# A stick-breaking attention: the kept share written over the scores in PSUM

## The edit

ScalarE makes the plain sigmoid first, waits until it is done, and then writes the kept share over the scores in PSUM. VectorE's scan reads the kept share there and writes its result to the SBUF tile as before. TensorE's waits for a free score bank, in `z`, in `project` and in `memory_steps`, are now on the scan instead of the sigmoid.

```diff
                         z = banks(2 * r)[:, 0:n]
-                        act.activation(keep[par][r][:, 0:n], z, ACT.Sigmoid, scale=-1.0).then_inc(keep_ready, 1)
                         act.activation(sig[par][r][:, ROW[r] - n:ROW[r] - 1], z[:, 0:n - 1], ACT.Sigmoid).then_inc(sig_ready, 1)
+                        act.wait_ge(sig_ready, row + 1)
+                        act.activation(z, z, ACT.Sigmoid, scale=-1.0).then_inc(keep_ready, 1)
...
                         dve.wait_ge(keep_ready, row + 1)
-                        k = keep[par][r][:, 0:n][:, ::-1]
-                        dve.tensor_tensor_scan(k, k, ones[:, width - n:width][:, ::-1], 0.0, ALU.mult, ALU.add
+                        k, out_ = banks(2 * r)[:, 0:n][:, ::-1], keep[par][r][:, 0:n][:, ::-1]
+                        dve.tensor_tensor_scan(out_, k, ones[:, width - n:width][:, ::-1], 0.0, ALU.mult, ALU.add
                                                ).then_inc(scanned, 1)
...
                         if not first:
-                            pe.wait_ge(sig_ready, row - 1)
+                            pe.wait_ge(scanned, row - 1)
...
                                     if piece == 3 or not start:
-                                        pe.wait_ge(sig_ready, free)
+                                        pe.wait_ge(scanned, free)
...
                                 else:
-                                    pe.wait_ge(sig_ready, free + (ROWS // 2 - 1))
+                                    pe.wait_ge(scanned, free + (ROWS // 2 - 1))
...
                                 if p in (1, 2):
-                                    pe.wait_ge(sig_ready, (KB - 1) * ROWS + 6 + (3 - p))
+                                    pe.wait_ge(scanned, (KB - 1) * ROWS + 6 + (3 - p))
                                 elif p in (10, 11):
-                                    pe.wait_ge(sig_ready, (KB - 1) * ROWS + 14 + (12 - p))
+                                    pe.wait_ge(scanned, (KB - 1) * ROWS + 14 + (12 - p))
```

## The computation

```python
z = jnp.einsum("bhqd,bhkd->bhqk", qb, kf) * scale
log_keep = jnp.where(mask, jax.nn.log_sigmoid(-z), 0.0)
later = lax.cumsum(log_keep, axis=3, reverse=True) - log_keep
log_a = jax.nn.log_sigmoid(z) + later
a = jnp.where(mask, jnp.exp(log_a), 0.0)
return jnp.einsum("bhqk,bhkd->bhqd", a, vf)
```

## The kernel as it stood

| | |
|---|---|
| median of 3 runs | 2619.14 us (2618.55 to 2621.78) |
| profiled execution, its time | 2626.81 us |
| profiled execution, its span | 2625.1 us |
| PE busy | 2547.0 us (97%) |
| DVE busy | 1804.9 us (69%) |
| ACT busy | 1210.2 us (46%) |
| POOL busy | 745.7 us (28%) |
| scans (L1920, 128 of them) | 204.5 us, from 1329.3 to 1845.2 us |
| products (L973, 128 of them) | 182.4 us |

### Its profile

The page is one execution under the profiler, slowest core; times in us unless marked ns, Lnnn a source line. Parts: engine busy times, 40 slices in busy tenths (PEclk is TensorE's granted clock), DMA queues, the critical chain, the costliest instruction groups (busy, mean ns, idle before and its releaser), DMA issues.

```text
span 2625.1 us, 34703 instructions
## 1 busy us (share of the span) xinstructions
PE 2547.0 (97%) x12264; PEld 2124.9 (81%) x12264; DVE 1804.9 (69%) x2243; ACT 1210.2 (46%) x2029; POOL 745.7 (28%) x537
## 2 busy tenths in 40 slices
PE   8899999999999999999999999997899999999999
PEld 7788887888888887887878888886788888887887
DVE  6576666167756667775678888887648765758667
ACT  6572333144434443335666666665323443434322
POOL 2513220102323223233024444443121322222322
PEclk9999999999999999999999999999899999999999
DMA  5411225213433446544111111112321352437634
GB/s 209 161 49 57 88 81 200 79 58 117 145 119 120 151 166 259 220 149 158 43 45 34 33 32 32 33 32 107 144 89 57 132 168 72 156 132 275 244 142 157
DMA packets 85922, 311.39 MB, mean 119 GB/s; under 512 B 10416, under 2 KB 10416, under 8 KB 73136
## 3 DMA queue, kind: packets, MB, share of 16 engines
q1 hardware_dynamic: 74304, 261.17, 28.1%
q0 software_dynamic: 11216, 42.47, 4.6%
q10 hardware_dynamic: 288, 6.29, 0.6%
HBM read 220.24 MB, written 89.65 MB: 118 GB/s over the span
## 4 chain that ended last, share of the span: by engine, by line
PE 82%; DVE 7%; issue 5%; DMA 2%; ACT 2%; POOL 1%; SPq 1%; DVEq 0%; ACTq 0%; POOLq 0%
PE ps L2361 25%; PE ps L2363 25%; PE ps L2362 25%; PE ps L2673 2%; DVE keep L1920 1%; PE ps L2622 1%; PE ps L2689 1%; PE ps L2690 1%; PE ps L2623 1%; DMA tile_lo<-d_tile 1%; POOL sig L973 1%; DVE tile_lo L2230 1%; DVE sk_lo L1950 1%; DVE w_lo L1602 1%; PE ps L2491 0%
## 5 line engine op out<-in xcount | busy, mean ns | idle before, releaser
L2361 PE MATMUL ps<-tile_hi,g_hi 128*128 128x512 f32 x1680 | 660.5, 393 | 7.7 <-DVE tile_lo L2230 5.2
L2363 PE MATMUL ps<-tile_hi,g_lo 128*128 128x512 f32 x1680 | 657.5, 391 | 0.0
L2362 PE MATMUL ps<-tile_lo,g_hi 128*128 128x512 f32 x1680 | 654.2, 389 | 0.0
L2361 PE MATMUL ps<-xg_hi,w_hi 128*128 128x512 f32 x1024 | 406.0, 396 | 4.5 <-DVE xg_lo L1790 3.3
L2363 PE MATMUL ps<-xg_hi,w_lo 128*128 128x512 f32 x1024 | 402.1, 393 | 0.0
L2362 PE MATMUL ps<-xg_lo,w_hi 128*128 128x512 f32 x1024 | 401.6, 392 | 0.0
L2361 PEld LDWEIGHTS ps<-tile_hi,g_hi 128*128 128x128 f32 x1680 | 315.8, 188 | 76.2 <-issue 6.1
L2363 PEld LDWEIGHTS ps<-tile_hi,g_lo 128*128 128x128 f32 x1680 | 315.7, 188 | 71.2
L2362 PEld LDWEIGHTS ps<-tile_lo,g_hi 128*128 128x128 f32 x1680 | 315.8, 188 | 68.7
L1500 ACT ACTIVATE g_hi<-quads 128x512 fp32r<-128x512 f32 x310 | 194.9, 629 | 355.9 <-PE ps L2363 326.5
L2159 DVE TENSOR_TENSOR g_lo<-quads,g_hi 128x512 fp32r<-128x512 f32 x310 | 283.5, 915 | 103.1 <-ACT g_hi L1500 99.0
(11 more groups left out here) (270 smaller groups left out, 4303.9 us busy)
## 6 DMA issues: line engine op xcount, KB each, us to landing
quads<-wpack SPq DMA_DIRECT2D x62, 1024.0 KB, 6.1
raw<-wpack SPq DMA_DIRECT2D x88, 512.0 KB, 3.2
d_split<-x SPq DMA_DIRECT2D x116, 256.0 KB, 6.3
tile_lo<-d_tile SPq DMA_DIRECT2D x30, 512.0 KB, 7.2
d_tile<-R SPq DMA_DIRECT2D x46, 256.0 KB, 6.4
d_tile<-x SPq DMA_DIRECT2D x46, 256.0 KB, 6.2
cquads<-wpack SPq DMA_DIRECT2D x10, 1024.0 KB, 4.9
tile_hi<-d_split SPq DMA_DIRECT2D x10, 1024.0 KB, 8.3
```

The lines of the kernel that those rows point to most:

```text
L2361: pe.matmul(out, whi, mhi, start=start, stop=False, skip_group_check=chained)
L2362: pe.matmul(out, whi, mlo, start=False, stop=False, skip_group_check=chained)
L2363: return pe.matmul(out, wlo, mhi, start=False, stop=stop, skip_group_check=chained)
```

## Timing with the edit

The edit hardly moved the run time (+0.26%).

The change makes the kernel a little slower: 2630.37 us (median of 7 runs, 2626.66 to 2632.01) beside 2621.49 us (7 runs, 2618.55 to 2625.69) for the kernel before on the same chips. The ratio is 1.0026, with a 95% interval of 1.0014 to 1.0037, so the loss is about 6.8 us (3.7 to 9.8).

A forecast was written before the change was run, and what follows sets the result against it. The prediction took TensorE, busy 63.36 of 65 us in the middle of the attention stage, as the bound. It added 2 us for seven pairs and 1 us for the last, +3 us, hence 2622 us, range 2613 to 2630.

The forecast's parts named there:

- the scan stood still beside GpSimd's product: Attention stage, VectorE: a scan reading PSUM no longer stands still beside GpSimd's product, saving about 4 us of VectorE a pair.
- the gain would bring little: Middle of the attention stage: TensorE bounds it, so the change can win under 1.7 us a pair, some 12 us over seven.
- New waits of VectorE for the kept share: Scans of 640- to 1024-key rows: waiting for both sigmoids, 0.3 to 1.03 us later, adds 6 us of waits a pair.
- the banks come free in time: Score banks, held until the scan ends: they should come free about 3 us before they are asked for.
- the size of the stall: Behind the 1024-key scan: aT_lo about 0.7 us late once in most pairs, partly won back; 0.3 us times seven, 2 us.
- The last pair, put at 1 us: Last pair: three or four scans lie open, each growing by about 1 us less what the product costs them; 1 us more.
- The way to the other side: Less VectorE lag ends TensorE's waits for aT_lo, about 1 us a pair, giving 2611 us; chance of faster 0.20.

## Review

### Why the prediction was right in its direction and short in its size

The main cause of the measured loss is the later start of the 1024-key scans. ScalarE now makes the plain sigmoid first, so the kept share of such a row is ready about 1.1 us later, and the product of that row, for which TensorE's next transposes wait, comes about half a microsecond too late once in every pair; in the six middle pairs the kernel falls back by 4.37 us in all, nearly all of it at this place. With the 1024-key rows alone put back to the old order and place, two of the 16 rows of a pair, the kernel took 2622.82 us beside 2623.89 for the kernel before (ratio 0.9998, 0.9988 to 1.0007), where the full change has 1.0026 (1.0014 to 1.0037).

Point by point:

- The forecast was 2622 us, 3 us over the 2619.14 it started from. Measured was 1.0026 times the kernel before, or 2625.9 us on that base, 6.8 us over it. I had given a time within 0.2% a chance of one half; it lies just beyond.
- That the scan stood still beside GpSimd's product, and that reading PSUM would free it, was right. The scans fell from 204.5 to 173.1 us, the 896-key scan from 2781 to 2024 ns and the 128-key scan from 1262 to 413 ns, which is 3.9 us of VectorE a pair against the 4 I had estimated. The Trainium skill's page "SBUF — State Buffer", section "Who interferes with whom", says that a VectorE instruction with two SBUF inputs contends with a GpSimd instruction that reads SBUF, and that one with at most one SBUF input, outside the two-port modes, doesn't; these numbers agree.
- That the gain would bring little was right for the reason given: VectorE's time wasn't what bound the stage. But it isn't nothing. With the order alone, the scan left in SBUF, the kernel took 2643.27 us (ratio 1.0081); against that, the scan from PSUM is worth about 0.55%, or 14 us. The trace of that kernel suggests why: its delayed scans also stood beside a product, and over three pairs TensorE waited 4.9 us for VectorE's low parts, where in the change it waited 2.3.
- New waits of VectorE for the kept share were put at 6 us a pair. They grew from 17.1 to 45.4 us over eight pairs, 3.5 a pair: too high.
- That the banks come free in time was right in the middle of the stage. With nothing changed but the banks held even longer, until the product, pairs 2 to 7 took 0.07 us less than in the kernel before. In the last pair that kernel lost 2.52 us, but mostly in the sixth item, where the change loses 0.1. The trace of the change shows one wait for a bank in the last pair, 1.3 us; the kernel with the 1024-key rows put back has the same wait and loses 0.57 us there, so the banks are not the main part of the change's 2.69.
- The step that failed is the size of the stall, "partly won back by shorter short scans: 0.3 us times seven, 2 us". It was 0.73 us a pair, 4.37 us in six pairs. I had the place and the 0.7 us right but not what waits: of it about 0.2 us is the low part of the transposed weights, and about 0.5 us the product of the 1024-key row itself. The 1024-key scan stood 1.55 us behind ScalarE, so a shorter scan ahead of it could not start it sooner, and the short scans behind it come too late for its product; they won none of it back. I had looked at VectorE's lag and not followed the row on to the instruction that needs it.
- The last pair, put at 1 us, lost 2.7. With the 1024-key rows put back it lost 0.6, so most of this too is those two rows. One thing was not a term at all, and what it cost by itself is not shown: behind the later scan, a pair of VectorE subtractions took 4.13 us beside GpSimd's product where it had taken 2.32 before, and the product took 2.88 instead of 4.02. The two changed places in who waits.
- The way to the other side, fewer waits for TensorE through shorter scans, was not taken by this change. With the plain sigmoid left out from the second pair on, so that the product multiplies what earlier rows left (no version to use) and the scan in PSUM starts as early as in the kernel before, the time was 2614.81 us beside 2624.5 (ratio 0.9958). How much of this is ScalarE's smaller load was not separated.

### What to carry to other kernels

A mean busy share doesn't price a delay; the row with the least slack does. For a change that moves a start, take the longest item, follow it to the instruction on the bounding engine that needs it, and compare the two times there: here the product ended 0.42 us before its reader, and the delay was over 1 us. Where one change carries a gain and a delay, put them apart by item size, since the few items without slack can keep the old order. And an experiment that adds instructions to a loop measures those as well: keep their number the same.

### What the runs showed of the hardware

- The scan of VectorE runs as fast from PSUM as from SBUF, 2286 ns for 1024 elements in both; from 413 ns for 128 elements to 2286 for 1024 it takes 2.1 ns an element.
- A VectorE scan with both inputs in SBUF that starts under a GpSimd product does nearly all of its work after the product's end. All 13 such scans of 896 keys in the kernel before ended 1.88 us after it, and all 15 of 128 keys 0.28 us after it; read from PSUM, under a product too, the same scans take 2.02 and 0.41 us from their start.
- One more wait instruction at each place in TensorE's loop where it waits for a score bank, 137 more instructions executed beside 34703, came with a loss of 4.8 us once in one trace and of 7.3 and 7.6 us in another, each time where the loop starts anew: a stop of 3.4 to 3.7 us, then some microseconds at a lower granted clock (0.56 over 6 us in one case; 1.00 is 2.4 GHz). With one wait at each place no such stop is in the traces. The queue that loads instructions moved 15 and 24 packets in the stretch of the loop, three around each stop, against 6 in the kernels without the stops, where none came after 1510 us. The Trainium skill's page "Runtime: NRT & Kernel Launch", section "Instruction fetch mechanics", says that a taken branch to code outside the fetched window forces a fetch before execution goes on; the packets agree with that, and no run here shows the size of the window.
